# A wait for the landing of each token tile's eight slot scatters in an MoE decoder layer

## The chip, the cores and the metric

The kernel runs on one core of one Trainium2 chip. The metric is the device time of one launch in microseconds (us), taken as the median of several runs. The engines are PE (TensorE), DVE (VectorE), ACT (ScalarE), POOL (GpSimd) and SP (SyncE, which issues most of the DMAs). An address such as L731 is a line of the kernel file.

## The reference

One decoder layer works on x of 1024 tokens by 1024 channels, in float32. A token-mixing sublayer (three recurrent branches and projections) is followed by a LayerNorm. Then comes a mixture of experts, which is the part that matters here, cut to its core:

```python
scores = sigmoid(x2d @ router_w)                    # 1024 tokens x 64 experts
top_idx = top 8 experts of each token, from the 4 best of 8 groups
w = scores at top_idx, normalised, times 2.5
for each block of rows that belong to one expert e: # rows sorted by expert
    yb = swiglu(x2d[rows], w1[e], w3[e], w2[e]) * weight of each row
    acc[rows] += yb
ffn = acc + swiglu(x2d, sw1, sw3, sw2)              # one shared expert for all tokens
x = layernorm(alpha * x + ffn)
```

Each token thus has eight (expert, weight) pairs, 8192 in all, and the kernel has to sort them into blocks of rows by expert.

## The kernel before, in words

**Layout.** Tokens lie in KD = 8 tiles of 128. Experts are processed in blocks of at most 128 rows, with overflow blocks for the experts that draw more. The table of slots says for each row of each block which token it holds and with what weight. It has two copies: `slt` in on-chip memory and `slotd` (named `slot_table` in the trace) in DRAM.

**Making the table.** After the router, POOL writes default entries into `slt` (L651 to L655), and SP stores it to DRAM (L553). DVE works out, for every token and each of its eight choices, the address of its row in the table (`i8[:, 2]`, L1277, which raises the semaphore `s_adr`), and the entry itself, token number and weight (`tokw`). POOL then scatters the entries to DRAM (L729 to L732): for each of the eight token tiles t and each of the eight choices j one indirect DMA, which writes 128 entries of 8 bytes, one for each partition. There are 64 of these DMAs, all to distinct rows; each adds 16 to the semaphore `s_scat` when it has landed.

**What the table is needed for.** SP waits for `s_scat` at 16 x 64 (L601), loads the table back (L602), and POOL waits for that load (L733). Then POOL names and issues the first gathers of token rows by block (`named_gather`: a small copy on L682, an indirect DMA on L674), and the first overflow gather (L687).

**What runs beside it.** The shared expert has no need of the table. PE computes its eight blocks of 128 tokens in order: `turn` transposes the rows of a block (L803), `hidden` and `output` multiply them (L809). PE's program is one queue: after `turn_hidden` for block 6 it does `turn(0, e_g, ...)` (L909) for the first routed block, which waits for the first gather. What is left of the shared expert (`hidden` of block 7, `output` of blocks 6 and 7) stands behind that in the queue. SP's program, in the same stretch, stores the outputs of shared blocks 0 to 5 (`shared_out`, L567), loads the rows of the later shared blocks (L561) and the weights of the first two routed experts (`weights`, L533: two 1 MB pieces for `load13`, one 1 MB piece for `load2`), and then stands at L601. The output of shared block 6 and the weights of the third expert on come behind that wait (L603 to L609).

**The routed experts.** After this a loop over bodies of six blocks runs to the end: SP streams 3 MB of weights for each block, ACT and DVE split them into two parts, POOL gathers rows and adds results into DRAM, and PE multiplies. A final LayerNorm closes the launch.

Of the kernel before, what the change touches and what calls it, by code (L numbers as in the profile page):

```python
# [30 lines left out]
E, TOPK, NG = 64, 8, 8  # L31
# [121 lines left out]
def build(nc, a, out, dbg=None):  # L153
    ctx = ExitStack()
    with ctx:
        def sem(name):
            return ctx.enter_context(nc.semaphore(name))
# [285 lines left out]
        s_scat = sem("slots_scattered")  # L443
# [195 lines left out]
        def tail_pool(pool, ch):  # L639
# [87 lines left out]
                    add_rows(i, j, ov)  # L727

            for t in range(KD):  # L729
                for j in range(TOPK):  # L730
                    g.indirect_dma_start(out=slotd, out_offset=bass.IndirectOffsetOnAxis(ap=i8[:, 2, t, j:j + 1], axis=0),  # L731
                                         in_=tokw[:, t, j, :], in_offset=None).then_inc(s_scat, 16)  # L732
# [851 lines left out]
        def _(pool):  # L1584
# [49 lines left out]
            for i in range(WT):  # L1634
                head(i)
            tail_pool(pool, ch)

        @block.tensor
# [962 lines left out]
```

## Time and profile before

| what | before |
|---|---|
| median of three runs | 2200.2 us (2199.58 to 2200.48) |
| the profiled execution's own time | 2211.39 us |
| its span in the trace | 2209.6 us |
| busy PE, DVE, ACT, POOL | 1975.3, 1279.0, 911.5, 500.1 us |
| mean granted TensorE clock | 0.942 of full speed |
| scatters on L731 | 64, the first begins at 1240.86 us, the last at 1324.22 us |

All durations below come from the one profiled execution, with times counted from the start of its span. A wait row names the engine and line that waited, and behind the arrow what it waited for. A row of the chain is one piece of the work that ended last, found by going back from the last instruction to what released each step. In a timeline row the bracket holds the idle time of the engine just before the instruction and what ended it. "issue" is time in which an engine waited for nothing that the profile shows. q1 is the DMA queue that SP feeds, q0 the one that POOL feeds.

### The profile page before, as it was taken

Reading aid. Unit: us, or ns where it says so; the run is one execution under the profiler, and the core shown is the slowest. Engines: PE = TensorE matmul, PEld = TensorE weight load, DVE = VectorE, ACT = ScalarE, POOL = GpSimd, SP = SyncE. Lnnn points to the kernel's source line nnn. Section 1 sums busy time; section 2 is a strip of 40 time slices with the busy share of each in tenths; the row PEclk is TensorE's granted clock in tenths of the full one; section 3 lists DMA queues with packets and bytes.
Section 4 is the critical chain, followed back from the end, with each engine's and each line's share of the span. In section 5 each row is a group of like instructions: output and inputs, shape, how many; then the busy total and the mean of one; then the engine's idle time right before and its main releaser. Section 6 shows DMA issues by size and latency. Waiting matters only on the chain.

```text
span 2209.6 us, 29327 instructions
## 1 busy us (share of the span) xinstructions
PE 1975.3 (89%) x10283; PEld 1501.1 (68%) x10283; DVE 1279.0 (58%) x2036; ACT 911.5 (41%) x1168; POOL 500.1 (23%) x365
## 2 busy tenths in 40 slices
PE   8995788899999989999994478999999999999885
PEld 3454455588888878888783366777777777777762
DVE  5538564354444563322556725777777777778766
ACT  1123120523131321211322125777777777778760
POOL 1000000031212210000000472443444344344320
PEclk9998886899999999999996798999999999999997
DMA  4101101011111132220432246999999999999976
GB/s 168 38 10 38 30 3 56 24 53 58 39 55 47 58 137 83 100 82 15 148 115 80 78 142 235 331 373 348 349 348 372 348 346 352 363 354 349 374 252 257
DMA packets 86733, 387.02 MB, mean 175 GB/s; under 512 B 15328, under 2 KB 20192, under 8 KB 59360
## 3 DMA queue, kind: packets, MB, share of 16 engines
q1 hardware_dynamic: 58592, 305.68, 36.3%
q0 software_dynamic: 28064, 80.30, 14.5%
q8 instruction: 50, 0.82, 0.1%
q14 instruction: 27, 0.22, 0.0%
HBM read 320.58 MB, written 64.18 MB: 174 GB/s over the span
## 4 chain that ended last, share of the span: by engine, by line
PE 71%; DVE 9%; DMA 8%; issue 5%; ACT 4%; POOL 3%; SPq 1%; DVEq 0%; POOLq 0%; ACTq 0%
PE ps L1789 23%; PE ps L809 20%; DMA wraw<-in_experts 6%; PE ps L1654 5%; PE ps L761 4%; POOL slot_table L731 3%; PE ps L869 2%; PE ps L1839 2%; PE ps L803 2%; PE ps L892 2%; PE ps L1665 1%; PE ps L1782 1%; DVE wlo L1286 1%; DVE N L2311 1%; PE ps L1742 1%
## 5 line engine op out<-in xcount | busy, mean ns | idle before, releaser
L1286 DVE TENSOR_TENSOR wlo<-wraw,whi 128x2048 fp32r<-128x2048 f32 x201 | 458.4, 2290 | 122.2 <-ACT whi L1008 113.7
L809 PE MATMUL ps<-whi,xgT 128*128 128x512 f32 x1184 | 391.5, 402 | 0.0
L809 PEld LDWEIGHTS ps<-whi,xgT 128*128 128x128 f32 x1184 | 223.7, 189 | 68.1 <-issue 18.5
L1008 ACT ACTIVATE whi<-wraw 128x2048 fp32r<-128x2048 f32 x134 | 253.9, 1921 | 23.1 <-DMA wraw<-in_experts 23.1
L809 PE MATMUL ps<-wlo,xgT 128*128 128x512 f32 x592 | 234.1, 396 | 0.0
L1789 PE MATMUL ps<-xh,rhi 128*128 128x512 f32 x576 | 227.8, 395 | 0.0
L1789 PE MATMUL ps<-xh,ringr 128*128 128x512 f32 x576 | 224.6, 390 | 0.0
L1789 PE MATMUL ps<-xl,rhi 128*128 128x512 f32 x576 | 224.1, 389 | 0.0
L809 PE MATMUL ps<-whi,hTs 128*128 128x512 f32 x592 | 204.8, 407 | 2.1 <-DVE hTs L1311 2.1
L697 POOL DMA_INDIRECT ffn_rows<-yo,sx x66 | 118.5, 1795 | 190.0 <-ACT yo L1040 159.9
L1913 ACT ACTIVATE sig<-ps,chan 128x512 f32<-128x512 f32 x48 | 33.1, 690 | 282.9 <-PE ps L1789 250.7
L706 POOL DMA_INDIRECT ffn_rows<-yoo,so x36 | 94.7, 2631 | 225.2 <-DMA ffn_rows<-yo,sx 149.1
L1654 PE MATMUL ps<-xT,ring 128*128 128x512 f32 x320 | 138.2, 593 | 0.0
L2372 DVE TENSOR_TENSOR ringr<-ring,rhi 128x1024 fp32r<-128x1024 f32 x36 | 44.7, 1244 | 152.3 <-ACT rhi L2014 151.9
L809 PEld LDWEIGHTS ps<-whi,hTs 128*128 128x128 f32 x592 | 113.3, 191 | 27.0 <-issue 2.4
L803 PE MATMUL ps<-ident,xg 128*128 128x128 f32 x592 | 79.7, 279 | 54.8 <-DVE xgT L1299 34.0
L1013 ACT ACTIVATE whi<-wraw 128x2048 fp32r<-128x2048 f32 x67 | 128.1, 1912 | 0.1
L809 PEld LDWEIGHTS ps<-wlo,xgT 128*128 128x128 f32 x592 | 112.0, 189 | 23.2
L1789 PEld LDWEIGHTS ps<-xh,ringr 128*128 128x128 f32 x576 | 108.1, 188 | 23.0
L1789 PEld LDWEIGHTS ps<-xl,rhi 128*128 128x128 f32 x576 | 108.3, 188 | 21.6
L1789 PEld LDWEIGHTS ps<-xh,rhi 128*128 128x128 f32 x576 | 108.2, 188 | 21.3
L1040 ACT ACTIVATE yo<-ps,wx 128x512 f32<-128x512 f32 x148 | 93.8, 685 | 68.7 <-PE ps L809 68.7
(454 smaller groups left out, 3434.1 us busy)
## 6 DMA issues: line engine op xcount, KB each, us to landing
wraw<-in_experts SPq DMA_DIRECT2D x201, 1024.0 KB, 11.0
ring<-in_w_in SPq DMA_DIRECT2D x52, 512.0 KB, 3.6
bring<-in_w_branch SPq DMA_DIRECT2D x24, 256.0 KB, 2.7
xT<-in_xT SPq DMA_DIRECT2D x4, 1024.0 KB, 9.5
mix_kept<-sig SPq DMA_DIRECT2D x16, 256.0 KB, 2.0
wout<-in_w_out SPq DMA_DIRECT2D x1, 4096.0 KB, 13.3
xrt<-in_x SPq DMA_DIRECT2D x8, 512.0 KB, 3.5
x_rows<-x SPq DMA_DIRECT2D x8, 512.0 KB, 2.6
```

The lines of the kernel that those rows point to most:

```text
L697: g.indirect_dma_start(out=accd[u], out_offset=bass.IndirectOffsetOnAxis(ap=sx[:, u:u + 1], axis=0), in_=yo[:, u, :], in_offset=None, comp ...
L706: g.indirect_dma_start(out=accd[u].rearrange("r (q c) -> (r q) c", q=4), out_offset=bass.IndirectOffsetOnAxis(ap=so[:, u:u + 1], axis=0), ...
L731: g.indirect_dma_start(out=slotd, out_offset=bass.IndirectOffsetOnAxis(ap=i8[:, 2, t, j:j + 1], axis=0), in_=tokw[:, t, j, :], in_offset=N ...
L761: ins = mm(ps[b][:], m[p][:, k], (woutr, woh)[q][:, k, cols], start=k == 0 and n == 0, stop=k == KD - 1 and n == 2)
L803: ins = tr(ps[q // 4][:, (q % 4) * P:(q % 4 + 1) * P], xg[:, k, q * P:(q + 1) * P], ident[:])
L809: ins = mm(o, left(x), w[slot][:, c0:c0 + HALF], start=first and n == 0, stop=last and n == 2)
L1008: A(whi[slot][:, H13[n]], wraw[slot][:, H13[n]], ACT.Copy).then_inc(e_hih, 1)
L1013: A(whi[slot][:, W2], wraw[slot][:, W2], ACT.Copy).then_inc(e_hio, 1)
L1040: A(yo[:, u, h * HALF:(h + 1) * HALF], ps[6 + h][:], ACT.Copy, scale=wx[:, u:u + 1]).then_inc(e_y[h], 1)
L1286: tt(wlo[slot][:, cols], wraw[slot][:, cols], whi[slot][:, cols].bitcast(F32), ALU.subtract).then_inc(done, 1)
L1654: ins = mm(ps[b][:], ring[:, slot, k, :], xT[:, k, h * HALF:(h + 1) * HALF], start=k == 0, stop=k == KD - 1)
L1789: ins = mm(o, w[p], x[q], start=first and n == 0, stop=last and n == 2)
```

## The change

Ahead of the eight scatters of token tile t, for t from 1 to 7, POOL waits until `s_scat` shows that all scatters of the tiles before have landed. The scatters, their order and their data are the same, and the wait of SP for all 64 is the same.

```diff
             for t in range(KD):
+                if t:
+                    pool.wait_ge(s_scat, 16 * TOPK * t)
                 for j in range(TOPK):
                     g.indirect_dma_start(out=slotd, out_offset=bass.IndirectOffsetOnAxis(ap=i8[:, 2, t, j:j + 1], axis=0),
                                          in_=tokw[:, t, j, :], in_offset=None).then_inc(s_scat, 16)
```

## Rows read from the trace of the kernel before

**Rows 1.** The page's chain that ended last: shares of the span by line.

```profile
PE ps L1789 23%; PE ps L809 20%; DMA wraw<-in_experts 6%; PE ps L1654 5%; PE ps L761 4%; POOL slot_table L731 3%; PE ps L869 2%; PE ps L1839 2%; PE ps L803 2%; PE ps L892 2%; PE ps L1665 1%; PE ps L1782 1%; DVE wlo L1286 1%; DVE N L2311 1%;
```

**Rows 2.** PE's waits from 1333 to 2209 us: total, times, longest.

```profile
PE ps L803 <- DMA xg<-x_rows,ix: 20.8, 1, 20.8
```

**Rows 3.** Chain of waits, 1324 to 1336 us: start, duration, what.

```profile
1324.22 2.09 DMA slot_table<-tokw,i
...
1326.33 1.96 DMA slt<-slot_table
...
1328.54 0.27 issue
1328.81 4.45 DMA xg<-x_rows,ix
...
1333.31 1.97 PE ps L803 x8
```

**Rows 4.** All scatters of L731: duration in ns, minimum, median, maximum.

```profile
L731 POOL DMA_INDIRECT slot_table<-tokw,i x64: 957/961/2542, 1240.9 to 1324.2; - x64
```

**Rows 5.** POOL's timeline, some of the scatters: start, duration, idle time before.

```profile
1253.38 0.96 POOL L731 DMA_INDIRECT slot_table<-tokw,i  x1 [0.30 <-issue]
...
1276.14 0.96 POOL L731 DMA_INDIRECT slot_table<-tokw,i  x1 [0.30 <-issue]
...
1283.73 0.96 POOL L731 DMA_INDIRECT slot_table<-tokw,i  x1 [0.30 <-issue]
...
1303.98 0.96 POOL L731 DMA_INDIRECT slot_table<-tokw,i  x1 [0.30 <-issue]
...
1314.10 0.96 POOL L731 DMA_INDIRECT slot_table<-tokw,i  x1 [0.30 <-issue]
```

**Rows 6.** Issues of DMAs on SP's timeline, 1274 to 1363 us.

```profile
1275.76 0.32 SPq L567 DMA_DIRECT2D ffn_rows<-yo  x1
...
1286.69 0.36 SPq L533 DMA_DIRECT2D wraw<-in_experts  x1
...
1326.33 0.32 SPq L602 DMA_DIRECT2D slt<-slot_table  x1
...
1347.08 5.78 SPq L533 DMA_DIRECT2D wraw<-in_experts  x4
```

**Rows 7.** SP's timeline, the last two stores of shared output, seen singly.

```profile
1304.26 0.32 SPq L567 DMA_DIRECT2D ffn_rows<-yo  x1
...
1313.76 0.32 SPq L567 DMA_DIRECT2D ffn_rows<-yo  x1
```

**Rows 8.** DMA packets of 1240 us to 1278.4, 1279.9, 1291, 1293.2, 1306.5, 1316.6, 1326.4.

```profile
q0 software_dynamic: 818, 0.03, 1.8%
...
q0 software_dynamic: 832, 0.03, 1.7%
...
q0 software_dynamic: 1066, 0.04, 1.7%
...
q0 software_dynamic: 1196, 0.04, 1.9%
...
q0 software_dynamic: 1511, 0.05, 1.9%
...
q0 software_dynamic: 1792, 0.06, 1.9%
...
q0 software_dynamic: 2048, 0.07, 2.0%
```

**Rows 9.** POOL's timeline in the routed loop, indirect DMAs behind waits.

```profile
1384.94 2.58 POOL L706 DMA_INDIRECT ffn_rows<-yoo,so  x1 [2.31 <-DMA ffn_rows<-yo,sx]
...
2145.40 1.55 POOL L697 DMA_INDIRECT ffn_rows<-yo,sx  x1 [5.18 <-DMA ffn_rows<-yo,sx]
```

**Rows 10.** Engines by window: PE, PEld, DVE, ACT, POOL, granted clock, DMA share, GB/s.

```profile
1333.30:1400.00 66.70, 64.81 (x398) 51.00 (x402) 42.07 (x57) 42.86 (x53) 15.67 (x13) 0.92 0.79 272
...
1500.00:1600.00 100.00, 97.51 (x679) 74.72 (x678) 75.40 (x100) 74.72 (x95) 40.96 (x25) 1.00 1.03 353
```

## The prediction

> **What bounds the kernel now.** I read the shares of the chain first: most of it is PE work, but 3% of the span are POOL's scatters on L731 [rows 1]. A change on POOL counts only if it lies on that chain, so next I asked whom PE waits for. From the shared expert's end on, its longest wait is a single one of 20.8 us, for the first gather of routed rows [rows 2]. The chain in order of time shows where this comes from: the last scatter begins at 1324.22 and lands 2.09 us later; SP at once issues the load of the table (1.96 us); POOL copies the indices and issues the gather (4.45 us); at 1333.31 PE starts [rows 3]. So while PE still works on the shared expert, POOL's scatters cost nothing, but PE comes to the end of what it can do at 1333.31 - 20.8 = 1312.5 us, and the scatters go on for 12 us more. A microsecond added to them is a microsecond more of PE's idle time.
>
> POOL's pace is its own: a scatter is 0.96 us of instruction and 0.30 us of gap, with no wait on anything [rows 4, 5]. From the scatter at 1253.38 to the last at 1324.22 there are 56 pitches [rows 3, 5], of 1.265 us each (1.27 below), and a tile of eight takes 10.12 us. The last scatter of tile 0 begins at 1253.38, those of the later tiles every 10.12 us after it, up to 1324.22.
>
> **The change, part by part.** Nothing is removed. Seven waits are added, one between any two tiles. Behind each on POOL stand the tile's eight scatters, and behind the last of them the table load on SP, the gathers and PE.
>
> *A wait with quiet DMA queues.* The row of before for the landing of a scatter is the last one's, 2.09 us from its begin [rows 3]. After a release, an indirect DMA of POOL begins 0.27 us later (copy to gather, [rows 3]). So the next tile begins 2.09 + 0.27 = 2.36 us after the last scatter instead of 1.27: 1.09 us for each wait. If the 0.27 us could run ahead of the release it would be 2.09 - 1.27 = 0.82 us; that is the lower bound. It can't be below nothing: POOL would have to find the landing done after 1.27 us.
>
> *A wait that meets a transfer.* How long a scatter takes beside SP's transfers isn't shown singly, but its packets are counted: 2048 for 64 scatters, 32 each, in order [rows 8]. By 1291 us 1066 packets have moved, 33.3 scatters; the 34th, begun at 1286.27 (two pitches on from the one at 1283.73, [rows 5]), is not in, 4.7 us after its begin. By 1293.2 there are 37.4, so it took no more than 6.9. In between runs the 1 MB weight load that SP issued at 1286.69 [rows 6]. A scatter behind such a load comes out with its end, then, at about 1293, whenever it was begun. So a landing takes from 2.09 to 6.9 us; where a wait falls decides.
>
> I go through the seven, with the shift that each inherits:
>
> 1. Tile 0's last, 1253.38, quiet: +1.09.
> 2. Tile 1's last, now 1264.6: I take it as quiet (step 4 makes its share unimportant): 2.18 in sum.
> 3. Tile 2's last was at 1273.61 and is now at 1275.8, beside a store that SP issued at 1275.76 [rows 6]. The scatter that before began at 1276.14 [rows 5] is the 26th: by 1278.4 half of it had moved (818 packets are 25.6 scatters), by 1279.9 all (832 are 26.0) [rows 8]. So it landed some 3.7 us after its begin. I take that: landing 1279.5, next tile at 1279.8 instead of 1274.87, 4.9 in sum.
> 4. Tile 3's last moves from 1283.73 [rows 5] to 1288.6, into the weight load. It lands with the end of that load, 1293.2. Tile 4 begins at 1293.5 instead of 1285.0: 8.5 in sum. This landing hardly depends on steps 1 to 3: a scatter begun anywhere from 1286.27 on waits for the same end, so the sum is pinned here at 7.9 to 8.7.
> 5. Tile 4's last, 1293.86 + 8.5 = 1302.3, lands at 1304.4, as the next store is issued (1304.26, [rows 7]); quiet: 9.6.
> 6. Tile 5's last, 1303.98 + 9.6 = 1313.6, just ahead of the store at 1313.76. Before, the same scatter at 1303.98 stood just ahead of the store at 1304.26 and hadn't landed by 1306.5 (1511 packets, 1536 would be 48 scatters); the one begun at 1314.10 was in by 1316.6 (1792 = 56 x 32) [rows 5, 7, 8]. So 2.5 to 3.3 us; I take 3.0, the wait then costs 2.0: 11.6.
> 7. Tile 6's last, 1325.7: SP has nothing left to issue, quiet: 12.7.
>
> Sum: 12.7 us, with bounds of 7 x 0.82 = 5.7 (never a collision, the gap hidden) and 7 x (6.9 + 0.27 - 1.27) = 41 (each wait meets a whole load). I take the walk, since it rests on the places of the actual transfers.
>
> A rule of the Trainium skill speaks against steps 3 and 4: its page "DMA: Bandwidth & Descriptors", section "Queues, rings and completion order", says that each DMA engine takes turns between the queues that have work, packet by packet. By this a scatter would have to let pass only a packet or two of the load and land almost as on a quiet queue; the sum would then be that of the first rival below. The trace speaks against it here: with four scatters begun between 1286.27 and 1290.1, none of the four was in by 1291 [rows 8].
>
> *What follows the scatters.* The table load, the gather and PE keep their durations. Nothing takes up the delay: after the store at 1313.76 [rows 7] SP issues nothing until the table load, and the next weights come at 1347.08, behind PE's work on the gathered rows [rows 6]. So SP, ACT, DVE and PE all shift together. The loop behind runs with the DMA engines full (share 1.03) and the clock at 1.00 [rows 10], so it has no room to catch up. PE's idle time goes from 20.8 to some 33.5 us; the first stretch after it has a granted clock of 0.92 [rows 10] already, and I cost no more for that.
>
> Against the profiled execution's own time, 2211.39 us, the sum gives 2224.1. The median of the runs shown is 2200.2, 11.2 below; the term is a difference in one stage, so I carry it over unchanged: 2200.2 + 12.7 = 2212.9 us.
>
> **The rivals.**
>
> *No collision.* Scatters slip between the packets of a load, and every wait costs the quiet 1.09: 7.6 us, 2207.8. For it: most boundaries are quiet. Against it: the counts of steps 3 and 4.
>
> *Restart costs.* After a wait the first indirect DMA could be slower: 2.58 us after a wait for a landing in the loop, while another after 5.18 us of waiting took 1.55 [rows 9]. If each of the seven cost 1.0 us more, this would be close to 20 us in all, 2220. Against it: the difference in those rows isn't tied to the wait, and 0.96 is the median of all 64 [rows 4].
>
> *Not slower.* The 0.96 us of a scatter might hold a wait for the queue's own backlog. With never more than eight in flight, every scatter would then get shorter, and from 12.7 / 64 = 0.2 us each the change would pay: 2200 or below. The place would be the tiles behind a load. Against it: the last scatters, with two in flight, take 0.96 like those that run beside the loads with several outstanding.
>
> *Taken up.* The change does what it says, but part of the shift is regained in the loop, because a gather or a weight load falls differently: half of it, 2206.5. The full DMA engines [rows 10] speak against it.
>
> **How the numbers follow.** The walk 0.65, no collision 0.13, restart costs 0.12, taken up 0.05, not slower 0.05. The walk's own range is 2210.5 to 2215. For the whole I take 2207.5 to 2216.5, which takes in the case without collisions and leaves out the upper rival and the small ones. What can be told from no change is 0.2%, 4.4 us. Slower by more: the first three and most of the fourth, 0.94; within: 0.04; faster: 0.02.
>
> **What would show it.** In the trace of the changed kernel POOL's L731 would still have 64 instructions at 0.96 us, and seven gaps of about 1.4 us or more ahead of tiles 1 to 7, the one ahead of tile 4 near 3.9 us, that ahead of tile 3 near 3.0, that ahead of tile 6 near 2.3. The last scatter would begin near 1337 and PE's wait on L803 would be about 33.5 us. PE would come to 1312.5 as before. The prediction is wrong in its main step if the scatters' end moves but the launch's end does not, and wrong in size if the gaps ahead of tiles 3 and 4 are like the others.

## The result and the profile after

The median is 2214.28 us, 14.2 us above the 2200.12 us of the kernel before beside it; the ratio is 1.0065 with a 95% interval of 1.0048 to 1.0081 (+10.6 to +17.8 us). Forecast were 2212.9 us and slower. The profiled execution took 2216.92 us, with a span of 2215.0 us.

The first view of after is POOL's timeline around the seven waits: start, duration, and in the bracket the idle time ahead of the scatter and what ended it (two lines of diff above it make L731 of before L733).

```profile
1233.31 2.20 POOL L733 DMA_INDIRECT slot_table<-tokw,i  x1 [52.79 <-issue]
...
1245.83 0.95 POOL L733 DMA_INDIRECT slot_table<-tokw,i  x1 [0.30 <-issue]
1248.19 0.95 POOL L733 DMA_INDIRECT slot_table<-tokw,i  x1 [1.41 <-DMA slot_table<-tokw,i]
...
1259.41 0.96 POOL L733 DMA_INDIRECT slot_table<-tokw,i  x1 [1.42 <-DMA slot_table<-tokw,i]
...
1272.67 0.95 POOL L733 DMA_INDIRECT slot_table<-tokw,i  x1 [3.47 <-DMA slot_table<-tokw,i]
...
1286.58 0.96 POOL L733 DMA_INDIRECT slot_table<-tokw,i  x1 [4.10 <-DMA slot_table<-tokw,i]
...
1297.79 0.96 POOL L733 DMA_INDIRECT slot_table<-tokw,i  x1 [1.42 <-DMA slot_table<-tokw,i]
...
1309.38 0.95 POOL L733 DMA_INDIRECT slot_table<-tokw,i  x1 [1.80 <-DMA slot_table<-tokw,i]
...
1320.58 0.95 POOL L733 DMA_INDIRECT slot_table<-tokw,i  x1 [1.41 <-DMA slot_table<-tokw,i]
...
1329.40 0.96 POOL L733 DMA_INDIRECT slot_table<-tokw,i  x1 [0.31 <-issue]
```

From the first begin to the last the scatters take 1329.40 - 1233.31 = 96.09 us; before it was 1324.22 - 1240.86 = 83.36. That is 12.73 us more; the walk had 12.7. Four of the seven gaps are the quiet 1.4 us, three are longer.

The delay goes on unchanged. PE's longest wait from 1333 us on (total, times, longest), against 20.8 us in [rows 2]:

```profile
PE ps L805 <- DMA xg<-x_rows,ix: 33.5, 1, 33.5
```

The chain behind the last scatter of after has the steps of [rows 3] at nearly their old lengths:

```profile
1329.40 2.10 DMA slot_table<-tokw,i
...
1331.52 2.13 DMA slt<-slot_table
...
1333.90 0.27 issue
1334.16 4.34 DMA xg<-x_rows,ix
...
1338.55 1.97 PE ps L805 x8
```

From the last scatter's begin to the span's end it is 885.6 us in after (2215.0 - 1329.40) and 885.4 before (2209.6 - 1324.22): nothing is given back, nothing is added.

**A reading to beware of.** The two spans differ by only 5.4 us. That isn't the effect of the change: after's first scatter happens to begin 7.55 us earlier than before's. The same store on SP's timeline shows where that arose, first of before, then of after:

```profile
35.83 157.69 SPq L1485 DMA_DIRECT2D ring<-in_w_in  x12
...
438.20 0.33 SPq L1538 DMA_DIRECT2D yB_kept<-u_tok  x1
```

```profile
35.54 156.97 SPq L1487 DMA_DIRECT2D ring<-in_w_in  x12
...
430.92 0.33 SPq L1540 DMA_DIRECT2D yB_kept<-u_tok  x1
```

Between 36 and 438 us, where the change has no instruction, the two executions drift apart by 7 us; the first scatter began anywhere from 1231 to 1241 us in the traces of this study. Below, effects are therefore read inside the stage, or from medians.

### The profile page after: what moved, and what is told of

It is laid out like the page before. It is cut to its first block, busy times and chain, and to the rows that moved or that the text cites. A ratio compares the mean times of both kernels' runs of the same rounds, so it can differ in the third digit from the quotient of the medians.

```text
span 2215.0 us, 29327 instructions
## 1 busy us (share of the span) xinstructions
PE 1966.6 (89%) x10283; PEld 1495.1 (67%) x10283; DVE 1278.7 (58%) x2036; ACT 910.2 (41%) x1168; POOL 501.7 (23%) x365
## 4 chain that ended last, share of the span: by engine, by line
PE 70%; DVE 9%; DMA 9%; issue 5%; ACT 4%; POOL 3%; SPq 1%; DVEq 0%; POOLq 0%; ACTq 0%
PE ps L1791 23%; PE ps L811 20%; DMA wraw<-in_experts 6%; PE ps L1656 5%; PE ps L763 4%; POOL slot_table L733 3%; PE ps L871 2%; PE ps L1841 2%; PE ps L805 2%; PE ps L894 2%; PE ps L1667 1%; PE ps L1784 1%; DVE wlo L1288 1%; DVE N L2313 1%; DMA slot_table<-tokw,i 1%
```

## The experiments

The theory: a wait costs the landing time of the last scatter less the pitch that it replaces; the landing is 2.1 us on quiet DMA queues and longer beside SP's transfers; and all of it reaches the end, since nothing covers POOL's last 12 us. "Scatter stage" is the time from the first scatter's begin to the last one's.

**e1: the wait without its landing.** Two semaphores in turn, each wait is for the tile before the last.

```diff
-                if t:
-                    pool.wait_ge(s_scat, 16 * TOPK * t)
+                if t > 1:
+                    pool.wait_ge(s_two[t % 2], 16 * TOPK * (t // 2))
```

> POOL waits ahead of tile t only for the landing of tile t-2 (two semaphores in turn), which is long done by then, so six waits stand in the program and none has anything to wait for. Theory (the cost is the landing itself): the scatters take 83.4 us from the first begin to the last, as without waits, with gaps of 0.30 us everywhere but where a tile meets a whole weight load. Rival (a wait costs POOL something of its own, as a restart): gaps of 0.6 us or more ahead of tiles 2 to 7, 85.5 us or more in all.

The stage took 83.22 us. All 64 scatters of e1, durations in ns and what ended the idle time before them (72.1 us in all are 52.9 ahead of the first and the usual 0.30 ahead of the others):

```profile
L734 POOL DMA_INDIRECT slot_table<-tokw,i x64: 954/958/2558, 1231.8 to 1315.0; - x64
...
  issue: 72.1, 64
```

No scatter was released by a DMA; a wait that finds its count there costs nothing that can be seen. e1 to e4 were executed once each, so they are read inside the stage alone.

**e2: only the dear waits.**

```diff
-                if t:
+                if t in (3, 4, 6):
```

> Only the three waits that were dear in the changed kernel (ahead of tiles 3, 4 and 6, gaps 3.47, 4.10 and 1.80 us). Theory (the price is set by what SP has on the DMA queues at that moment): without the shifts of the other waits tile 2's last scatter falls on a quiet queue (gap 1.4), tile 3's last just ahead of a store (about 3.0), tile 5's last on a quiet queue (1.4): 83.4 + 4.9 = 88.3 us from first to last begin. Rival (the price belongs to these tiles, their rows or addresses): the gaps stay 3.5, 4.1 and 1.8, 91.8 us.

POOL's timeline of e2, the three waits:

```profile
1268.95 0.96 POOL L733 DMA_INDIRECT slot_table<-tokw,i  x1 [2.76 <-DMA slot_table<-tokw,i]
...
1283.44 0.96 POOL L733 DMA_INDIRECT slot_table<-tokw,i  x1 [4.69 <-DMA slot_table<-tokw,i]
...
1304.75 0.96 POOL L733 DMA_INDIRECT slot_table<-tokw,i  x1 [1.42 <-DMA slot_table<-tokw,i]
```

The stage took 91.19 us, close to the rival's 91.8, but neither side's gaps came: 2.76, 4.69 and 1.42 instead of 1.4, 3.0, 1.4 or of 3.47, 4.10, 1.80. All three changed for the same tiles, which speaks for the place, but my places were wrong: in this execution SP's transfers stood some 1.1 us later against the scatters (the third 1 MB piece of weights was issued 27.8 us after the first scatter, 26.7 in after). Alone, this run decides nothing.

**e3 and e4: the same waits with the weight loads out of the way.**

```diff
-            load13(0, 0)
             for b in range(SHB - 2):
...
-                if b == 0:
-                    load2(0, 0)
-                elif b == 1:
-                    load13(0, 1)
-                elif b == 2:
-                    load2(0, 1)
             sp.wait_ge(s_scat, 16 * KD * TOPK)
             sp.dma_start(slt[:, SHB:NBT], ...)
+            for j in range(2):
+                load13(0, j)
+                load2(0, j)
```

> The kernel before, with SP's loads of the first two routed experts' weights (6 MB) issued behind the load of the slot table instead of beside the scatters. Control for the next run. Scatters: 83.4 us from first to last begin, as before, by both theories. The end comes later by both, since PE then waits for the weights.

> The same with the seven waits. Theory (a wait is dear only where a transfer of SP is in front): without the weight loads most gaps are 1.4 us, and a store or row load of 0.5 MB adds 1 to 2 us at one or two of them: 91 to 94 us from first to last begin, and the gaps ahead of tiles 3 and 4 sum to under 6 us instead of 7.57. Rival (dear for other reasons): 96.1 us as in the changed kernel, gaps of 3.5 and 4.1 ahead of tiles 3 and 4.

Without waits the stage took 83.22 us, with them 93.30 (spans 2212.6 and 2222.2). POOL's timeline of e4, ahead of tiles 3 and 4:

```profile
1274.99 0.96 POOL L729 DMA_INDIRECT slot_table<-tokw,i  x1 [1.42 <-DMA slot_table<-tokw,i]
...
1288.57 0.96 POOL L729 DMA_INDIRECT slot_table<-tokw,i  x1 [3.80 <-DMA slot_table<-tokw,i]
```

The gap ahead of tile 3 fell from 3.47 to the quiet value, that ahead of tile 6 from 1.80 to 1.40; only tile 4's stayed long, where a store and a row load of 0.5 MB each were issued at 1283.43 and 1283.80, just as the last scatter of tile 3 began (1283.82). The sum at tiles 3 and 4 is 5.22 us. So the rival (96.1) falls: the long gaps go with what SP has in flight, and a store and a row load can do it too. Of the 12.7 us, 10.1 stay without the weight loads. The run doesn't remove the loads alone, since everything after the first gap shifts: in e4 the store of 1273.93 came 1.3 us after tile 2's last scatter began, in after 0.1 us, and the gap ahead of tile 6 had no weight load near it in either.

**e5: the dose.**

```diff
                 for j in range(TOPK):
+                    if t or j:
+                        pool.wait_ge(s_scat, 16 * (TOPK * t + j))
```

> A wait for the landing ahead of each scatter, 63 instead of 7. Theory (each wait costs the landing less the pitch it replaces, 1.1 us on a quiet queue, more beside a transfer, and all of it reaches the launch's end): 63 x 1.1 = 69 us and 15 to 25 us for the transfers met, 168 to 178 us from first to last begin, PE's wait for the first gather 105 to 115 us, time 2285 to 2297. Rival (part of a delay of POOL is taken up in the routed loop): the same scatters, but the time grows by less than PE's wait does, by half or so: about 2245.

The median was 2294.21 us beside 2206.35 of the kernel before, ratio 1.0402 (1.0375 to 1.0428), 87.9 us more. The stage took 171.69 us, 88.3 more, and PE's wait was

```profile
PE ps L805 <- DMA xg<-x_rows,ix: 108.3, 1, 108.3
```

or 87.5 us more than 20.8. The three differences agree within 1 us: what the waits add, PE waits longer, and the launch is longer. From the last scatter on it took 885.2 us, as ever.

e5 also gives the clearest view of what a wait meets. Of its 63 gaps 55 are 1.39 to 1.44 us. The four longest, 5.31 to 5.71 us, stand behind scatters that began within 0.4 us of an issue of weights on SP's timeline (at 1248.05, 1260.03, 1269.44 and 1279.29 us; the scatters at 1248.44, 1260.15, 1269.06 and 1279.23). The first and the last of the four on POOL's timeline of e5:

```profile
1255.11 0.96 POOL L733 DMA_INDIRECT slot_table<-tokw,i  x1 [5.71 <-DMA slot_table<-tokw,i]
...
1285.50 0.96 POOL L733 DMA_INDIRECT slot_table<-tokw,i  x1 [5.31 <-DMA slot_table<-tokw,i]
```

From the scatter of 1292.87 us on, when SP has no weights left to load ahead of the table, no gap is above 1.44.

**e6 and e7: the same waits under cover.**

```diff
-                for j in range(TOPK):
+                for j in range(TOPK // 2):
...
-            sp.wait_ge(s_scat, 16 * KD * TOPK)
+            sp.wait_ge(s_scat, 8 * KD * TOPK)
```

> The kernel before with only the first four of each token's eight slots scattered (32 scatters; the other slots keep their default entries, so those rows stay out of the routed sum). Control for the next run: the scatters end near 1283 us, ahead of PE's last work before the gather, PE's wait of 20.8 us is gone and the time is about 2180.

> The same half of the scatters with the seven waits. Theory (waits cost only because nothing covers POOL there): the scatters take some 8 to 12 us longer but still end ahead of PE, PE's wait for the gather stays near 0 and the time is that of the control, within 2 us. Rival (the waits cost wherever they stand, for instance by holding other DMAs): 4 to 12 us more than the control.

The medians were 2192.85 (ratio 0.9945, 0.9930 to 0.9959) and 2196.39 us (0.9962, 0.9949 to 0.9975); the intervals overlap. The waits cost more here than I had thought, since six of the seven stood beside a transfer of SP (gaps of 1.90 to 5.27 us): the stage took 42.84 us without them and 65.36 with them. But PE's wait was the same, 9.1 and 9.0 us. It wasn't near 0, and the control wasn't at 2180, for a reason that SP's timeline of e6 shows:

```profile
1291.14 19.31 SPq L567 DMA_DIRECT2D ffn_rows<-yo  x3
1310.50 0.42 SPq L602 DMA_DIRECT2D slt<-slot_table  x1
```

The table load stands in SP's queue behind the store of shared block 5, which waits for ACT, so it can't go before 1310.5 however early the scatters end. It went 74.4 us after the first scatter in both (1310.50 - 1236.14 and 1308.02 - 1233.63). With 22.5 us of added waits hidden and the table load in its place, cover is shown. The medians differ by 3.5 us, more than the 2 us of the expectation, and the spans from the table load on by 1.7 us (885.3 in e7 against 883.6), on which nothing here decides.

**e8 to e12: can the open stretch be covered?** PE idles 20.8 us while block 7 and two outputs of the shared expert stand behind the gather's turn in its queue. ACT's and DVE's orders were changed to match.

```diff
             turn_hidden(c, 0)
-            turn(0, e_g, 16, SHB)
             hidden(c + 1, 1, 0, 0)
             output(c, 0, 0)
             c = SHB - 1
             turn_hidden(c, 1)
+            output(c, 0, 0)
+            turn(0, e_g, 16, SHB)
             turn(1, e_g, 16, SHB + 1)
```

> No waits. PE does what is left of the shared expert (hidden of block 7, outputs of blocks 6 and 7) ahead of the turn that needs the first gather, and ACT and DVE split the first two routed experts' weights ahead of it. Theory (the end of the scatters, not PE, sets when the routed blocks start): about 11 us of PE work moves into the idle stretch, PE's wait falls from 20.8 to about 9 us, and the time falls by 11 us or more, with the splits by up to 19: 2181 to 2189. Rival (the routed loop is bounded by its weight stream, which starts when it starts): under 4 us gained.

2198.74 us beside 2202.47, ratio 0.9978 (0.9968 to 0.9988): faster than both kernels, but by 3.7 us in the medians (2.6 to 7.0 by the interval) and not 11. PE's wait for the gather did fall to 10.1 us, but another of 3.57 us came up behind it. The chain of e8 runs over DVE:

```profile
1321.71 1.81 ACT whi L1008
1323.54 11.14 DVE wlo L1289 x5
1334.68 1.21 DVE xgT L1302 x2
1336.03 1.94 PE ps L803 x8
```

I had put all of DVE's subtractions for the first weights ahead of the turned rows in DVE's queue; the rows of the first routed block waited for them, and with them PE's second turn at 1336.03. The first turn shows a larger loss, on PE's timeline of e8 and then SP's:

```profile
1330.49 1.97 PE L803 MATMUL ps<-ident,xg 128*128 128x128 f32 x8 [10.08 <-DMA xg<-x_rows,ix]
```

```profile
1321.00 25.27 SPq L533 DMA_DIRECT2D wraw<-in_experts  x4
```

The first gather, begun at 1322.08, landed in 8.4 us and not in the 4.45 of [rows 3]. In the kernel before, SP issues the next weights only at 1347.08 [rows 6], since the store of shared block 6 stands in front; with the shared work done first they go out at 1321.00, ahead of the gather. The share of busy DMA engines in the gather's stretch was 1.00, against 0.48 in the kernel before.

> The same order with the seven waits. Theory (PE still waits for the gather, so the waits are still in the open): 12 to 13 us more than the run without waits. Rival (the cover is now long enough): within 3 us of it.

2219.20 us, ratio 1.0077 (1.0064 to 1.0090), 20 us above e8 and not 12 to 13. The stage took 103.02 us, 19.8 more than in e8, and PE's wait for the gather was 19.9 longer (30.0 against 10.1), so the whole cost arises in the stage again, but only 14.0 of it are gaps. The rest are slow scatters, on POOL's timeline of e9:

```profile
1321.17 0.95 POOL L733 DMA_INDIRECT slot_table<-tokw,i  x1 [1.41 <-DMA slot_table<-tokw,i]
1322.43 3.00 POOL L733 DMA_INDIRECT slot_table<-tokw,i  x1 [0.31 <-issue]
1325.73 1.90 POOL L733 DMA_INDIRECT slot_table<-tokw,i  x1 [0.30 <-issue]
...
1332.34 1.90 POOL L733 DMA_INDIRECT slot_table<-tokw,i  x1 [0.31 <-issue]
1334.54 0.95 POOL L733 DMA_INDIRECT slot_table<-tokw,i  x1 [0.30 <-issue]
```

All five slow ones began beside DVE's five subtractions, into which the waits had pushed them (DVE's timeline of e9):

```profile
1322.30 11.10 DVE L1291 TENSOR_TENSOR wlo<-wraw,whi 128x2048 fp32r<-128x2048 f32 x5 [6.31 <-ACT whi L1010]
```

e10 issued the third expert's weights ahead of the table load (the lines moved from behind the wait are left out here):

```diff
+            shared_out(SHB - 2)
+            load13(0, 2)
+            shared_out(SHB - 1)
+            load2(0, 2)
             sp.wait_ge(s_scat, 16 * KD * TOPK)
```

> The order of e8 without waits, and SP stores the outputs of shared blocks 6 and 7 and loads the third expert's weights (3 MB) ahead of its wait for the scatters. Theory (the routed loop runs with full DMA engines, so a head start of 3 MB at some 350 GB/s is worth up to 8.6 us): 4 to 9 us below e8. Rival (the loads hold up the last scatters, the table load and the gather by as much): no gain on e8, or a loss.

2206.10 us, ratio 1.0020 (1.0008 to 1.0032): the gain of e8 was lost, as the rival had it, though not at the scatters, which kept their pace. The table load came late: it was issued 7.3 us after the last scatter's begin (1316.71) instead of the 2.1 of [rows 3], since SP stood at the store of shared block 7 until 1322.42. It then takes 7.53 us behind the weights, against 1.96 in [rows 3], and the gather 6.14. SP's timeline of e10, and the chain:

```profile
1322.42 0.33 SPq L567 DMA_DIRECT2D ffn_rows<-yo  x1
```

```profile
1323.97 7.53 DMA slt<-slot_table
...
1333.39 6.14 DMA xg<-x_rows,ix
```

e11 moved the subtractions between the last scatter and the gather's landing; e12 put two of them beside the scatters:

```diff
             hidden_low(c)
+            for n in range(2):          # e12 only
+                split13(1, slot_of(0), n)
             hid(1, c + 2, c)
```

> The order of e8 without waits, with ACT's splits of the first two experts' weights put between its shared work, and DVE's four subtractions for them in the stretch between the last scatter and the gather's landing, the fifth behind the turned rows. In e8 they stood on the chain for 11.1 us, from 1323.5 to 1334.7, while the gather had long landed. Theory (that is what e8 lost): 6 to 8 us below e8, about 2191 to 2193, all scatters but the first few at 0.96 us. Rival (the weight stream bounds the routed loop from its start): the time of e8, within 2 us.

> As e11, with the first two of DVE's four subtractions some 5 us earlier, beside the last scatters. Theory (POOL's indirect DMA is slowed while DVE works on a 128x2048 float32 subtraction: in e9 five scatters took 1.9 to 3.0 us exactly while five of them ran): three or four scatters of 1.8 to 2.6 us at the end, the last scatter 3 to 5 us later, time up to 4 us above e11. Rival (the slow scatters in e9 came from the waits or the weight loads): all late scatters at 0.96 us, and the time of e11 or below.

e11 took 2199.13 us, ratio 0.9983 (0.9970 to 0.9997), no better than e8. The subtractions were off the chain, but the expectation was wrong that the gather "had long landed" in e8: it landed there only at 1330.4. PE's second turn began 5.54 us after the first in e8 (1336.03 and 1330.49) and 4.55 after it in e11 (1341.84 and 1337.29), so the subtractions had cost about 1 us and not 11. The gather was slow again, 7.82 us, begun while SP's next weight load was being issued (from 1328.11), and its own instruction took 2.76 us beside DVE's work. The rival's time came true, and what bounds the routed loop from there on was not tested. The chain of e11:

```profile
1326.46 2.24 DMA slt<-slot_table
1329.42 7.82 DMA xg<-x_rows,ix
```

e12 took 2202.39 us, ratio 1.0007 (0.9991 to 1.0022); its stage was 86.72 us against 83.22 in e11. Of its last six scatters the four beside DVE's work, and no other, are slow:

```profile
1308.19 2.33 POOL L731 DMA_INDIRECT slot_table<-tokw,i  x1 [0.30 <-issue]
1310.82 1.89 POOL L731 DMA_INDIRECT slot_table<-tokw,i  x1 [0.30 <-issue]
1313.01 0.96 POOL L731 DMA_INDIRECT slot_table<-tokw,i  x1 [0.30 <-issue]
1314.28 0.95 POOL L731 DMA_INDIRECT slot_table<-tokw,i  x1 [0.30 <-issue]
1315.54 2.17 POOL L731 DMA_INDIRECT slot_table<-tokw,i  x1 [0.30 <-issue]
1318.01 1.89 POOL L731 DMA_INDIRECT slot_table<-tokw,i  x1 [0.30 <-issue]
```

DVE's timeline of e12 has its subtractions at the same places:

```profile
1307.38 4.49 DVE L1290 TENSOR_TENSOR wlo<-wraw,whi 128x2048 fp32r<-128x2048 f32 x2 [1.38 <-ACT whi L1008]
...
1314.59 4.48 DVE L1290 TENSOR_TENSOR wlo<-wraw,whi 128x2048 fp32r<-128x2048 f32 x2
```

The 3.5 us in the stage are shown; of the times the intervals overlap.

## Why the prediction was right

**What bounds the kernel:** right. POOL's scatters set the gather, PE waits for it, 33.5 us as forecast. e5 shows the one-to-one passage at seven times the size, e6 and e7 the reverse under cover.

**The quiet wait, 1.09 us:** right. The four quiet gaps are 1.41 to 1.42 us, 1.11 more than 0.30 each. That the 0.27 us follow the release shows in the same gaps: 0.95 + 1.41 = 2.36, as worked out. The first scatter behind each wait took 0.95 to 0.96 us, and e1 shows that the wait itself is free, so "restart costs" falls.

**Waits beside transfers:** right in kind, a little off in size. From the gaps less 0.30 the wait ahead of tile 3 cost 3.17 us (forecast 2.7), tile 4's 3.80 (3.6), tile 6's 1.50 (2.0). The errors nearly cancel, partly by luck: in e2, with 1.1 us of offset between SP and POOL and smaller shifts, the same gaps were 0.4 to 0.7 us off those of after. Step 3 also names only the store of 1275.76, while SP's timeline of the kernel before has two pieces of weights right behind it:

```profile
1276.85 0.87 SPq L533 DMA_DIRECT2D wraw<-in_experts  x2
```

Which of them held up tile 2's last scatter isn't shown. A scatter that had to let pass only little of a load would have found gaps near 1.4 us everywhere, 7.6 us in all; after and e5 show scatters that stay behind a transfer for several microseconds. The Trainium skill's rule of taking turns ("DMA: Bandwidth & Descriptors", section "Queues, rings and completion order"), read as in the prediction, doesn't give these times; how much of a load one turn moves is shown by no run here, so the rule itself is not refuted.

**Nothing takes it up:** right. 885.6 us behind the last scatter against 885.4, and the same in e5.

**The other rivals:** "not slower" falls, since scatters with at most eight in flight take 0.95 to 0.96 us as before. "No collision" is wrong by the three long gaps of after and by e5's; "taken up" by e5's one-to-one passage.

**The size:** the stage grew by 12.73 us, the median by 14.2, with an interval of 10.6 to 17.8 that holds both. Where the difference of 1.4 us arises was not shown.

## What to carry to other kernels

A wait for a DMA's landing between batches of a pipelined stream costs the landing less the pitch, at every batch, and it matters only where the stream's end is the last to arrive; read both from the chain before. The price isn't a constant of the wait: walk through the batches and look what the other queues have in flight at each landing. And when an idle stretch is filled or a transfer moved into it, ask what stood there unseen: here weight loads that came out earlier ran beside the gather and the table load, which took longer and used up much of the gain.

## What was not expected of the hardware

An indirect DMA of POOL takes about twice its time and more while DVE subtracts two 128x2048 float32 tiles in on-chip memory: 1.9 to 3.0 us instead of 0.96 in e9, 1.89 to 2.33 in e12, and the gather of e11 2.76. In e11 ACT's splits of the same weights ran beside the last scatters and left them at 0.95 to 0.96 us, so it isn't these. The same explains three slow scatters at the start of the stage, which I had passed over: 2.20 us in the first row of after above, and the maximum of 2542 ns in [rows 4]. In after they begin at 1233.31, 1235.82 and 1242.98 us, and DVE's timeline has such subtractions from 1232.28 to 1236.77 and from 1242.41 to 1244.69. A plain copy on POOL is held up too: L682 took 2.20 us at 1332.53 in e8, beside the five subtractions, against 0.19 in the kernel before. The Trainium skill states a rule that fits: its page "SBUF — State Buffer", section "Who interferes with whom", says that a DVE instruction with two inputs in SBUF contends with a GpSimd instruction that reads SBUF. The traces agree as to when. That page of the Trainium skill infers that the writing of descriptors doesn't suffer from this operation; the rows show the whole instruction longer, and no run here tells whether it is the reading of the indices or the writing of descriptors that is held up.
